# Output projection of a hybrid decoder layer in two passes over token halves, with the first norm of half of the tokens inside the second pass

### Which function is being tuned?

```python
mix = jnp.einsum('bte,ed->btd', jnp.concatenate([attn, conv_out], axis=-1), w_out)   # 2048 x 2048
h = layer_norm(ALPHA * x + mix, ln1_g, ln1_b)
f = jnp.einsum('btf,fd->btd', jnp.square(jax.nn.relu(jnp.einsum('btd,df->btf', h, w_mlp1))), w_mlp2)   # 2048 -> 8192 -> 2048
y = layer_norm(ALPHA * h + f, ln2_g, ln2_b)
```

### Which lines change?

The projection runs twice over the 16 tiles of output features, for 288 tokens each time, so 32 GEMMs of half the matmuls; the projection weights are loaded and split in both passes. Residual, running sum and mean work on the half at hand. In the second pass, the norm of the first token half is done between the GEMMs (the sums of squares as 32 small matmuls behind GEMMs 2 to 5 of the pass), and the operands of M1 and M2 (`h_a`, both of the first token half alone) are made there too. After the second pass, TensorE does the first halves of M1 and M2 while the norm of the second token half runs, the eight turns make the five other operands (`h_u`), and the first halves of these five products are done feature tile pair by feature tile pair. At the start of the down-projection one wait stands behind two loads instead of ahead of them.

```diff
-S_MLP = S_OUT + KT
+S_OUT2 = S_OUT + KT
+S_MLP = S_OUT2 + KT
...
-H_ROW = {M1: 0, M3: 1, M2: 2, M5: 3, M6: 4, M7: 5, M4: 6}
+HA_ROW = {M1: 0, M2: 1}
+HT_ROW = {M3: 0, M5: 1, M6: 2, M7: 3, M4: 4}
...
-        mix_hi = at("mix_hi", A0, [P, KT, T], F32R)
-        mix_lo = at("mix_lo", A0 + KT * T * 4, [P, KT, T], F32R)
+        mixs = at("mixs", A0, [P, 2, 2, KT, TH], F32R)
         HK = 7 * 2 * TH * 4
-        h_b = at("h_b", A0, [P, KT // 2, 7, 2, TH], F32R)
-        h_raw = [at(f"h_raw{i}", a, [P, 4, TH]) for i, a in enumerate((A0 + 7 * HK, A0 + 6 * HK, A0 + 8 * HK))]
+        h_a = at("h_a", A0, [P, KT // 2, 2, 2, TH], F32R)
+        h_u = at("h_u", A0 + KT * T * 4, [P, KT // 2, 5, 2, TH], F32R)
+        h_r = at("h_r", A0 + KT * T * 4, [P, KT // 2, 5, 2, TH])
         y_t = at("y_t", A0, [P, KT, T])
-        x_r = [at(f"x_r{i}", B0 + 4608 * i, [P, 2, T]) for i in range(XR)]
+        x_r = [at(f"x_r{i}", B0 + 2304 * i, [P, 2, TH]) for i in range(XR)]
...
+            def load_x(n, i, p):
+
+                sp.dma_start(x_r[n][:, :, :], x_dram[:, bass.ds(XR * i + n, 1), :, p * TH:(p + 1) * TH].rearrange("p k m t -> p (k m) t")
+                             ).then_inc(s_xr[n], 16)
 
             for n in range(XR):
                 if n >= 2:
                     load(S_OUT + n, out_loads(S_OUT + n, n // 2, n % 2))
-                load_x(n, 0)
+                load_x(n, 0, 0)
             with sp.Fori(1, KT // XR) as i:
                 for n in range(XR):
                     load(S_OUT + n, out_loads(S_OUT + n, 2 * i + n // 2, n % 2), it=XR * i)
                     sp.wait_ge(s_acc, 2 + S_OUT + n + 1 - XR + XR * i)
-                    load_x(n, i)
+                    load_x(n, i, 0)
+            with sp.Fori(0, KT // XR) as i:
+                for n in range(XR):
+                    load(S_OUT2 + n, out_loads(S_OUT2 + n, 2 * i + n // 2, n % 2), it=XR * i)
+                    sp.wait_ge(s_acc, 2 + S_OUT2 + n + 1 - XR + XR * i)
+                    load_x(n, i, 1)
...
-            sp.wait_ge(z_p[M4], NU + 1)
             f_load(M3, 0, 0)
             f_load(M2, 0, 0)
+            sp.wait_ge(z_p[M4], NU + 1)
...
+            with act.Fori(0, KT // 2) as i:
                 for u in range(2):
                     split_hi(act, S_OUT + 2 + u, i)
+
+            def half_of(k, p):
+                return h_t[:, k, p * TH:(p + 1) * TH]
+
+            def square(k, p):
+
+                act.wait_ge(l_sub, KT * p + k + 1)
+                if k >= NSH:
+                    act.wait_ge(l_acc, NSQ + KT * p + k + 1 - NSH)
+                nc.scalar.activation(sqh[k % NSH][:, :], half_of(k, p), ACT.Square).then_inc(l_sq, 1)
+
+            def root(p):
+
+                act.wait_ge(l_eps, 2 * p + 1)
+                nc.scalar.activation(rstd[0:64, :], rstd[0:64, :], ACT.Sqrt).then_inc(l_sd, 1)
+
+            def keep_rep(p):
+
+                act.wait_ge(l_rep, p + 1)
+                nc.scalar.activation(h_sum[:, p * TH:(p + 1) * TH].rearrange("p (q t) -> p q t", q=2), ps[:, 4:8:3, 0:TQ], ACT.Copy).then_inc(l_sd, 1)
+
+            def shift(k, p):
+
+                act.wait_ge(l_mul, KT * p + k + 1)
+                nc.scalar.activation(half_of(k, p), half_of(k, p), ACT.Identity, bias=pars_t[:, LN1B + k:LN1B + k + 1]).then_inc(l_aff, 1)
+
+            def blocks_of(j):
+                return h_t[:, 2 * j:2 * j + 2, :].rearrange("p k (h t) -> p (k h) t", h=2)
+
+            def high_a(j):
+
+                act.wait_ge(l_aff, 2 * j + 2)
+                nc.scalar.activation(h_a[:, j, :, 0, :], blocks_of(j)[:, 0:3:2, :], ACT.Copy).then_inc(h_hi_, 1)
+
             nc.scalar.activation(pt_f[:, 0:1], w_of[:, 0:1], ACT.Sqrt)
+            for i in range(KT):
+                if i < KT - 2:
+                    split_hi(act, S_OUT2 + 2 + i)
+                if i < 4:
+                    for k in range(4 * i, 4 * i + 4):
+                        square(k, 0)
+                if i == 5:
+                    root(0)
+                if i == 6:
+                    keep_rep(0)
+                if 6 <= i < 14:
+                    shift(2 * i - 12, 0)
+                    shift(2 * i - 11, 0)
+                    high_a(i - 6)
...
+            for k in range(KT):
+                square(k, 1)
+            root(1)
+            keep_rep(1)
             for k in range(4):
-                shift(k)
+                shift(k, 1)
             for j in range(MP):
                 h_high(j)
                 if j < MP - 2:
-                    shift(2 * j + 4)
-                    shift(2 * j + 5)
+                    shift(2 * j + 4, 1)
+                    shift(2 * j + 5, 1)
                 if j == 6:
                     act.wait_ge(z_p[M5], 1)
                     high_14(1, 1, 64)
...
+                    nc.vector.tensor_tensor(mixs[:, :, 1, k, :], mix[:, k, :].rearrange("p k (h t) -> p h k t", h=2), mixs[:, :, 0, k, :].bitcast(F32),
+                                            ALU.subtract).then_inc(s_mlo, 1)
...
+            def residual(s, k, u, p, i=0):
 
                 done(s, XR * i)
-                view = h_t[:, bass.ds(XR * i + u, 1), :].rearrange("p k (h t) -> p (k h) t", h=2)
-                dve.wait_ge(s_xr[u], 16 + 16 * i)
-                x_part = [x_r[u][:, m, :].rearrange("p (h t) -> p h t", h=2) for m in range(2)]
-                dc(nc.vector.scalar_tensor_tensor(view, x_part[0], ALPHA, acc(s), ALU.mult, ALU.add))
+                view = h_t[:, bass.ds(k, 1), p * TH:(p + 1) * TH].rearrange("p k t -> p (k t)")
+                dve.wait_ge(s_xr[u], 16 + 16 * i + KT // XR * 16 * p)
+                dc(nc.vector.scalar_tensor_tensor(view, x_r[u][:, 0, :], ALPHA, ps[:, 2 * (s % 2), 0:TH], ALU.mult, ALU.add))
                 dc.wait()
-                nc.vector.scalar_tensor_tensor(view, x_part[1], ALPHA, view, ALU.mult, ALU.add).then_inc(s_acc, 1)
...
+            def add_up(s, k, p, it=0):
 
                 dve.wait_ge(s_acc, s + 3 + it)
-                dve.wait_ge(l_sum, (KT + 1) * turn + 1 + k)
-                nc.vector.tensor_tensor(h_sum[:, :], h_sum[:, :], h_t[:, bass.ds(k, 1), :].rearrange("p k t -> p (k t)"),
+                dve.wait_ge(l_sum, KT * p + 1 + k)
+                half = slice(p * TH, (p + 1) * TH)
+                nc.vector.tensor_tensor(h_sum[:, half], h_sum[:, half], h_t[:, bass.ds(k, 1), half].rearrange("p k t -> p (k t)"),
                                         ALU.add).then_inc(l_sum, 1)
...
+            def subtract(k, p):
+
+                half = h_t[:, k, p * TH:(p + 1) * TH]
+                nc.vector.tensor_tensor(half, half, ps[:, 4, 0:TH], ALU.subtract).then_inc(l_sub, 1)
+
+            def variance(p):
+
+                dve.wait_ge(l_acc, NSQ + KT * (p + 1))
+                nc.vector.tensor_scalar(rstd[0:64, :], ps[0:64, 5, 0:TQ], EPS, None, ALU.add).then_inc(l_eps, 1)
+
+            def invert(p):
+
+                dve.wait_ge(l_sd, 2 * p + 1)
+                nc.vector.reciprocal(rstd[0:64, :], rstd[0:64, :]).then_inc(l_eps, 1)
+
+            def scale_1(k, p):
+
+                half = slice(p * TH, (p + 1) * TH)
+                nc.vector.scalar_tensor_tensor(h_t[:, k, half], h_t[:, k, half], pars_t[:, LN1G + k:LN1G + k + 1], h_sum[:, half],
+                                               ALU.mult, ALU.mult).then_inc(l_mul, 1)
+
+            def blocks_of(j):
+                return h_t[:, 2 * j:2 * j + 2, :].rearrange("p k (h t) -> p (k h) t", h=2)
+
+            def low_a(j):
+
+                dve.wait_ge(h_hi_, j + 1)
+                nc.vector.tensor_tensor(h_a[:, j, :, 1, :], blocks_of(j)[:, 0:3:2, :], h_a[:, j, :, 0, :].bitcast(F32), ALU.subtract).then_inc(h_lo_, 1)
+
+            for i in dc.turns(KT // XR, XR):
                 for u in range(XR):
-                    residual(S_OUT + u, i, u)
-                    add_up(S_OUT + u, XR * i, 0, XR * i + u)
+                    residual(S_OUT + u, XR * i + u, u, 0, i)
+                    add_up(S_OUT + u, XR * i + u, 0, XR * i)
                     split_lo(dve, S_OUT + u + 2, XR // 2 * i)
-            i = KT // XR - 1
-            for u in range(XR):
-                if u == XR - 1:
+            for i in range(KT):
+                if i == KT - 1:
                     sum_1(0, 0, 64)
                     sum_23(0, 0)
                     low_14(0, 0)
                     sum_4(0, 0)
-                residual(S_OUT + u, i, u)
-                add_up(S_OUT + u, XR * i, 0, XR * i + u)
-                if u < XR - 2:
-                    split_lo(dve, S_OUT + u + 2, XR // 2 * i)
-
-            def norm_dve(turn, h_t):
-
-                dve.wait_ge(l_mean, turn + 1)
+                residual(S_OUT2 + i % XR, i, i % XR, 1, i // XR)
+                add_up(S_OUT2 + i, i, 1)
+                if i < KT - 2:
+                    split_lo(dve, S_OUT2 + i + 2)
+                if i == 0:
+                    dve.wait_ge(l_mean, 1)
+                if i < 4:
+                    for k in range(4 * i, 4 * i + 4):
```

(213 more changed lines are left out.)

42 lines of the change are left out of this document (10 added, 32 removed).

### What does the profiler show before the change?

How to read it: one execution, slowest core, us unless ns; L and a number is a source line. 1 busy time by engine, 2 the same in 40 slices (tenths; PEclk the granted TensorE clock), 3 DMA queues, 4 the chain that set the end, 5 groups by cost and what they waited for, 6 DMA issues and landing times.

```text
span 2775.1 us, 52028 instructions
## 1 busy us (share of the span) xinstructions
PE 2615.5 (94%) x20033; PEld 2486.9 (90%) x20033; DVE 1956.2 (70%) x3064; ACT 1047.7 (38%) x1311; POOL 51.9 (2%) x106
## 2 busy tenths in 40 slices
PE   8999999997888989976999999999889999999996
PEld 8999999995555669966999999999889999999995
DVE  4688732326763453359888888888778888888897
ACT  3111111116764441135555555555423333333334
POOL 0000000000001100000000000000000000000000
PEclk9999999998999999987999999999999999999998
DMA  8776643316015644323555555555786556655532
GB/s 247 231 231 212 186 76 76 91 32 232 0 76 197 222 159 133 122 62 102 181 191 197 196 185 190 180 180 180 269 290 192 177 177 201 189 185 176 185 112 69
DMA packets 470707, 457.36 MB, mean 165 GB/s; under 512 B 47740, under 2 KB 418644, under 8 KB 459830
## 3 DMA queue, kind: packets, MB, share of 16 engines
q1 hardware_dynamic: 465370, 389.02, 44.4%
q0 software_dynamic: 4608, 67.11, 6.4%
q10 hardware_dynamic: 652, 0.18, 0.0%
HBM read 367.70 MB, written 96.80 MB: 167 GB/s over the span
## 4 chain that ended last, share of the span: by engine, by line
PE 64%; DVE 6%; DMA 2%; issue 2%; ACT 2%; SPq 1%; DVEq 0%; POOL 0%; ACTq 0%; POOLq 0%
PE ps L2235 48%; PE ps L1899 7%; PE ps L2041 1%; PE ps L2152 1%; DMA sg<-in_cache_slc,idx 1%; PE ps L2051 1%; PE ps L2104 1%; DVE pS L1385 1%; PE ps L2065 1%; SPq L526 1%; PE ps L2117 1%; PE ps L2130 1%; DVE y_t L1617 0%; DVE h_t L1617 0%; ACT pS L834 0%
## 5 line engine op out<-in xcount | busy, mean ns | idle before, releaser
L934 ACT ACTIVATE w_sh<-w_s 128x1024 fp32r<-128x1024 f32 (+1 forms) x512 | 473.7, 949 | 818.3 <-PE ps L2235 527.7
L2235 PE MATMUL ps<-h_b,w_sh 128*128 128x288 f32 x3584 | 716.7, 296 | 30.0 <-DVE h_b L1642 21.6
L2235 PE MATMUL ps<-f_b,w_sh 128*128 128x288 f32 x3584 | 717.0, 296 | 21.1 <-DMA f_b<-f_scratch 14.4
L1537 DVE TENSOR_TENSOR w_sl<-w_s,w_sh 128x1024 fp32r<-128x1024 f32 (+1 forms) x512 | 554.4, 1089 | 125.0 <-ACT w_sh L934 124.6
L2235 PEld LDWEIGHTS ps<-h_b,w_sh 128*128 128x128 f32 x3584 | 577.3, 189 | 31.9 <-DVE h_b L1642 14.9
L2235 PEld LDWEIGHTS ps<-f_b,w_sh 128*128 128x128 f32 x3584 | 576.4, 189 | 24.4 <-DMA f_b<-f_scratch 12.6
L2235 PE MATMUL ps<-h_b,w_sl 128*128 128x288 f32 x1792 | 528.5, 295 | 0.0
L2235 PE MATMUL ps<-f_b,w_sl 128*128 128x288 f32 x1792 | 528.3, 295 | 0.0
L738 ACT ACTIVATE w_hi<-w_raw 128x2048 fp32r<-128x2048 f32 x61 | 116.9, 1917 | 615.0 <-PE ps L1899 614.0
L2235 PEld LDWEIGHTS ps<-h_b,w_sl 128*128 128x128 f32 x1792 | 340.6, 190 | 0.0
L2235 PEld LDWEIGHTS ps<-f_b,w_sl 128*128 128x128 f32 x1792 | 340.2, 190 | 0.0
(11 more groups left out here) (272 smaller groups left out, 2622.6 us busy)
## 6 DMA issues: line engine op xcount, KB each, us to landing
w_s<-in_w_mlp SPq DMA_DIRECT2D x512, 256.0 KB, 3.8
f_scratch<-f_st SPq DMA_DIRECT2D x32, 2016.0 KB, 8.9
f_b<-f_scratch SPq DMA_DIRECT2D x56, 1152.0 KB, 8.1
w_raw<-in_w_in SPq DMA_DIRECT2D x90, 512.0 KB, 5.1
x_r<-x_scratch SPq DMA_DIRECT2D x16, 576.0 KB, 5.1
wb<-in_cache_win SPq DMA_DIRECT2D x8, 1024.0 KB, 7.1
w_raw<-in_w_out SPq DMA_DIRECT2D x64, 128.0 KB, 2.9
w_raw<-in_w_out SPq DMA_DIRECT2D x16, 512.0 KB, 4.2
```

The lines of the kernel that those rows point to most:

```text
L934: nc.scalar.activation(w_sh[m][:, :, :], blocks, ACT.Copy).then_inc(z_h[m], 1)
L1537: nc.vector.tensor_tensor(w_sl[m][:, :, :], blocks, w_sh[m][:, :, :].bitcast(F32), ALU.subtract).then_inc(z_l[m], 1)
L2235: last = nc.tensor.matmul(ps[:, bank, 0:TH], w[b][:, at_, cols], acts(k, x), start=(start and k == 0 and n == 0), stop=(stop and k == CK - ...
```

### How long did it take before?

| | kernel before |
|---|---|
| median of 3 runs | 2775.2 us |
| profiled execution, its own time | 2776.95 us |
| its span in the trace | 2775.1 us |
| PE busy (share of the span) | 2615.5 us (94%) |
| DVE busy | 1956.2 us (70%) |
| ACT busy | 1047.7 us (38%) |
| 880 to 1222 us, most of the projection: PE busy, DVE busy, DMA share | 322.68, 141.28 us, 0.45 (151 GB/s) |
| 1222 to 1250 us, the norm: PE busy, DVE busy, granted PE clock | 11.66, 23.57 us, 0.72 |
| 1250 to 1290 us, the eight turns: the same | 17.37, 38.92 us, 0.63 |
| 1290 to 1301 us: the same | 11.00, 10.08 us, 0.90 |
| 1301 to 1345 us, the MLP: the same | 44.00, 38.71 us, 1.00 |

### Faster or slower?

Change in run time: -0.28%.

The changed kernel has a median of 2765.49 us over 8 runs, the kernel before 2774.07 us beside it: a ratio of 0.9972, with a 95% interval of 0.9962 to 0.9981, so about 7.8 us faster (the two medians alone differ by 8.6 us). The profiled execution took 2763.7 us, its span is 2762.0 us. DVE is busy for 2005.3 us (73%), ACT for 1083.4 us (39%), PE for 2617.4 us (95%).

The account below looks back on a forecast made before the run. The prediction took TensorE to stand mostly idle behind VectorE between projection and MLP. About 16 us gained there, less 5 and 3 lost in the projection, made 8 us faster: 2767 us, range 2759 to 2778.

Parts of the forecast that it names:

- the terms of the gain: Between projection and MLP: norm 5.6 us less, turns 8 us less, matmuls behind the last turn 3.2 us less; about 16 us.
- The norm in the handover: From last projection product to the norm's closing scaling: only the second half's norm stays, 15.5 us, 5.6 less.
- The price of one such subtraction: In the second half's norm: subtractions shrink from 748 to some 450 ns, as other 288-column operations take.
- The eight turns: Scaling to last operand split, 47.3 us: halved scalings 6 us, fewer splits about 4, ScalarE waits cost 2; 8 us less.
- Behind the last turn: First-half M1 and M2 already done, so TensorE has 51 matmuls left instead of 75, at 0.133 us each: 3.2 us less.
- The start of the first pass: First projection GEMM paced by the mix's low parts, the next waits for a 2.3 us weight split: about 5 us lost.
- The mean, squares and spread of the first half: Now between projection GEMMs, as 32 of 128 small matmuls and two more: about 3 us lost.
- The rival: Projection: DMA share rises to some 0.65, each of 32 GEMMs waits 0.6 us for split weights; 19 us lost, 2786 us; no chance given.
- The moved wait: At the start of the down-projection, one wait placed behind two loads: claimed to give nothing.

### Why was the prediction right, and which of its terms were off?

The main cause, by experiment: half of the first norm and two of seven operands are made while TensorE is busy with the second pass of the projection, and no longer while it waits. From the last projection GEMM to the first finished MLP block (the handover) the kernel took 93.8 us before and 76.5 us after. With the same two passes, but the first half's norm and operands put behind the second pass, this took 100.2 us and the kernel 1.0033 of the kernel before, instead of 0.9972. So hiding that work is worth 0.6% of the time, and it pays for two passes that alone lose.

Point by point:

- Forecast: 8 us faster, from 16 gained less 5 and 3 lost (the terms of the gain add up to 16.8). Measured: a ratio of 0.9972, 7.8 us. In the traces 17.2 us were gained in the handover and 12.3 lost in the projection, 5.0 us net against one trace of the kernel before and 7.2 against another. The gain came nearly as forecast, by misses of both signs; the loss was 4 us larger than forecast. That the total still met the forecast is in part luck, as the two traces of the kernel before differ by 2.2 us in these stretches alone, and by 3.1 us behind them.
- The norm in the handover was put at 15.5 us instead of 21.1, 5.6 less. It took 13.7, 7.3 less. The two terms of the forecast came as priced: the 16 subtractions were to save 0.3 us each and took 5.91 us instead of 10.72, 4.8 less, and up to the first of them 0.8 us were saved by shorter residuals and sums. What the forecast left out are 1.7 us. VectorE did three splits of weights between the last subtraction and the variance (2.9 us) before; one of the three now runs ahead of the subtractions, while the mean is awaited, which gives 1.1 us. From the variance to the scaling it took 3.0 us instead of 3.6.
- The price of one such subtraction was put at some 450 ns. The Trainium skill ("VectorE: DVE Perf Modes", section "The TRN2 errata") gives a float32 tensor-tensor addition of N columns (N + 151) / 0.96 ns. For 288 columns that makes 457 ns, an estimate; the trace agrees within 3%, with a mean of 446 ns. Back to back, all 16 took 5.91 us, 0.36 us from one start to the next, and 0.66 us before, with 576 columns. So a row's mean duration overstates a run of independent operations, whose price is in the merged line of the timeline; here the difference of 0.3 us was the same by both.
- The eight turns were to take 8 us less. They took 39.5 us instead of 47.3, 7.8 less, again by two misses of opposite signs: the scalings saved 4.8 us instead of 6 (0.3 us each, as for the subtractions), the splits 0.5 us a turn, 4 us in all, as forecast, and VectorE's longer waits for ScalarE, in the last two turns, took 1.2 us instead of 2.
- Behind the last turn 75 matmuls were to become 51, for 3.2 us. 2.1 us came. The reason given for it, that M1 and M2 of the first half are already done, was wrong: with these two products moved behind the other five, the handover took 76.3 us, the same. TensorE stands for 11.7 us during the sixth and seventh turn, waiting for the low parts of the next weights, and their 24 matmuls find room ahead of that wait. By the order of the products, the shorter list has two other sources: M4's first half moved forward, and M1's second half, whose operand is ready early, no longer holds back M5 until the turns end. These two were not tried one by one.
- The start of the first pass was to lose 5 us: a half GEMM has 6.4 us of matmuls, but the low parts of the mix come over 10.8 us, and the next GEMM waits for a weight split of 2.3 us behind them. This came as forecast: the second half GEMM started 13.1 us behind the first low part. With the mix split by token halves the low parts ended 1.6 us sooner, and so did the second GEMM start, so the splits pace the start. The loss was 5.9 us against one trace of the kernel before (21.4 us to the end of two half GEMMs, 15.6 us to that of the full one) and 4.6 us against the other (16.8 us). Of this, 1.5 us are the clock: TensorE stood for 1.5 us ahead of the second GEMM, and over 3 us of this GEMM (1022.84 to 1025.84) the granted clock was 0.50, the lower of its two levels (1.2 GHz). In two other kernels with the same start and the same wait it stayed at 1.00 (2.4 GHz), and the two GEMMs ended 19.9 us behind the first low part. The kernel with the split mix took 0.9984 of the kernel before, as the edit itself put 6.8 us between the passes; with that mended it ran at 0.9956 (0.9940 to 0.9973) of the kernel before, too close to 0.9972 to tell.
- The mean, squares and spread of the first half, now between GEMMs, were to cost 3 us and cost 6.3. This is the term that was mis-sized most: the profile's row counts 128 small matmuls, of which the first half was taken to have 32. The half's 32 instructions are 64 of the 128 records, since each of these float32 matmuls is recorded as two. With 14 of the 16 squares left out, the second pass was 4.1 us shorter.
- The rival, that weights fetched twice would make each of 32 GEMMs wait 0.6 us, did not come: in the first pass the GEMMs come every 6.40 us, exactly half of 12.80, with the DMA engines busy for 0.72 of the time instead of 0.46. The share of 0.45 that the rival set out from is that of a stretch from 880 us on, of which the first 135 us lie ahead of the projection; later in the projection it was 0.34 before and 0.66 after. Splitting, residual and norm fitted beside the GEMMs, as VectorE still waited 0.3 to 0.6 us for the end of each GEMM in the fullest intervals.
- The moved wait at the start of the down-projection was to give nothing, and behind the handover the program takes 1457.2 us after and 1455.8 and 1458.9 before.

### What carries over to other kernels?

Work that keeps TensorE waiting between two stages can be moved under the stage before, if that stage can be cut in halves along the tokens; the cut costs what paces the first half (here the splits of its operand) and each small matmul slipped in between. Price an inserted instruction by its records, not by its calls, and a run of independent operations by their distance, not by their duration. When an engine's own wait on the way gets longer or shorter, look which of its other work can move into it. Before counting a product as saved, look whether TensorE has a wait later in which it would have run anyway.

### What did the runs show of the hardware that was not expected?

A gap with 16 records of the small float32 matmuls (128 by 32, 144 columns) cost 1.29 us between GEMMs, and one with 4 records, with 14 of the 16 squares left out, 0.55 us: about 0.06 us a record and 0.3 us for the gap itself, an estimate from these two.

The same wait of TensorE came with a lower clock in some executions and not in others. In five kernels, one trace of each, TensorE stood for 1.5 us ahead of the second projection GEMM. Behind that wait the granted clock was 0.50 over some 3 us in two of the traces, and 1.00 throughout in the other three.

One execution of a kernel on this single core ran at a mean granted clock of 0.743 and took 3243 us, where four others of the same kernel took 2761 to 2766 us. In eight stretches of 2 us in its MLP, from 1600 to 1616 us, each shows 0.75, a level between the 0.50 and 1.00 of the other traces.
